# Mean squares of an encoder layer taken from token rows on ScalarE instead of from transposed x, and four late weight slices loaded ahead of the bias rows

### Which function is being tuned?

```python
def rms_norm(x, g):
    return x * lax.rsqrt(jnp.mean(x * x, axis=-1, keepdims=True) + EPS) * g

# x (1, 1024, 1024) f32; w_in (1024, 3328); 8 heads A, 8 heads B on 2 KV heads, head size 64
h = rms_norm(x, ln_g)
qa, ka, va, ga, qb, kb, vb, gb = split(h @ w_in)
qa, ka = rms_norm(qa, qn_a) * scale, rms_norm(ka, kn_a)       # per head
ya = mixture_of_dilations(qa, ka, va, rel_bias)               # banded windows, T5 bias
qb, kb = rope(rms_norm(qb, qn_b)) * scale, rope(rms_norm(kb, kn_b))
yb = gqa_dense_blocks(qb, kb, vb)                             # dense softmax over 1024 keys
y = concatenate([ya * silu(ga), yb * silu(gb)])
x = x + y @ w_out
x = x + (p @ w_ple) * sigmoid(x @ w_pgate)
```

### What was edited?

The mean squares come from the token rows themselves. All 1024 rows of x (x_rows, in the order of the core's tokens) are now an input in place of the own 128 (x_own); ScalarE issues their loads, three in stage 1 and five in stage 2, into three buffers, and squares each tile of 128 rows with an accumulated sum in steps 0 to 5 of stage 2. GpSimd's additions and TensorE's column sums are gone; VectorE scales the sums in three parts. VectorE and ScalarE do parts of steps 6 and 7 in another order, and VectorE takes the sums and norms of an item ahead of the low slices. The slices of late_ht are issued ahead of the bias rows.

```diff
-X_APART = 3
-SQUARE_ORDER = (0, 3, 1, 4, 2, 5, 6, 7)
-SQUARES = {2: (0,), 3: (3, 1), 4: (4, 2), 5: (5,), 6: (6,), 7: (7,)}
-def hybrid_layer(nc, xT, x_own, pT, ln_g, w_in, w_out, w_ple, w_pgate, rel_bias,
+ROW_BUFFERS = 3
+SQUARES = {0: (0,), 1: (1, 2), 2: (3,), 3: (4,), 4: (5,), 5: (6, 7)}
+STATS = {1: (0, 1), 4: (1, 4), 5: (4, MT + 1)}
+def hybrid_layer(nc, xT, x_rows, pT, ln_g, w_in, w_out, w_ple, w_pgate, rel_bias,
                  gains_c, ident_c, onehot_c, mask_c, cs_c, out):
...
         gates = alloc(ctx, "gates", [P, D_MODEL])
+        x_n2 = alloc(ctx, "x_rows2", [P, D_MODEL])
         small = alloc(ctx, "small", [P, 256])
...
         with ExitStack() as st:
-            xs = alloc(st, "x_apart", [P, X_APART, SEQ])
-            x_sqs = alloc(st, "x_square", [P, 2, SEQ])
-            x_acc = alloc(st, "x_squares", [P, SEQ])
+            alloc(st, "raw_1", [P, 8, 512])
+            x_n = [alloc(st, f"x_rows{i}", [P, D_MODEL]) for i in range(2)]
         with ExitStack() as st:
...
             pTr = alloc(st, "pT_split", [P, 2, 2, P], F32R)
+        xn = x_n + [x_n2]
         gT = small[:, 0:8]
...
         x_in = [sem(f"x_in{k}") for k in range(KT)]
-        x_sq, x_sum, stat_mm = sem("x_sq"), sem("x_sum"), sem("stat_mm")
+        xn_in = [sem(f"xn_in{i}") for i in range(ROW_BUFFERS)]
+        xn_sq = sem("xn_sq")
         x_first = [sem(f"x_first{i}") for i in range(2)]
...
-            if k < X_APART:
-                return xs[:, k, c0:c1]
             return hT_in[:, k, SEQ + HD + c0:SEQ + HD + c1]
...
-        def squared(eng, k):
-            eng.wait_ge(x_sq, SQUARE_ORDER.index(k) + 1)
         def slice_in(eng, s):
...
         N_ITEMS = 10
-        STAT_BANK = ps[:, 6, 0:MT + 1]
...
             sp.wait_ge(kb_norm, 1)
-            sp.dma_start(xo[:, :], x_own[:, :]).then_inc(own_in, 16)
+            sp.dma_start(xo[:, :], x_rows[0:P, :]).then_inc(own_in, 16)
...
-            for s in range(S_OUT + 8, S_OUT + IN_HT + 1):
+            for s in range(S_OUT + 8, S_OUT + IN_KB):
                 load_slice(s)
             sp.wait_ge(strip_out, 16)
-            sp.wait_ge(acc_ready, ACC_OUT)
             for h in range(BIASES):
                 load_bias(h)
-            for s in range(S_OUT + IN_HT + 1, S_OUT + IN_KB):
-                load_slice(s)
             sp.dma_start(pTs[:, :, :], pT.rearrange("(k p) t -> p k t", p=P)).then_inc(p_in, 16)
...
-            def add_squares(i):
-                gp.wait_ge(x_sq, i + 1)
-                if i >= 2:
-                    gp.wait_ge(x_sum, i - 1)
-                gp.tensor_tensor(x_acc[:, :], x_acc[:, :], x_sqs[:, i % 2, :], ALU.add).then_inc(x_sum, 1)
             def split_slice(s):
...
-            for i in range(1, KT):
-                add_squares(i)
             for s in range(S_GATES, S_VA):
...
-            def square_x(k):
-                i = SQUARE_ORDER.index(k)
-                if i >= 3:
-                    act.wait_ge(x_sum, i - 2)
-                if k == 0:
-                    act.wait_ge(x_first[1], 16)
-                act.activation(x_sqs[:, i % 2, :] if i else x_acc[:, :], x_raw(k, 0, SEQ), ACT.Square)\
-                    .then_inc(x_sq, 1)
+            def load_rows(m):
+                if m >= ROW_BUFFERS:
+                    act.wait_ge(xn_sq, m - ROW_BUFFERS + 1)
+                act.dma_start(xn[m % ROW_BUFFERS][:, :], x_rows[m * P:(m + 1) * P, :])\
+                    .then_inc(xn_in[m % ROW_BUFFERS], 16)
+            def square_rows(m):
+                act.wait_ge(xn_in[m % ROW_BUFFERS], 16 * (m // ROW_BUFFERS + 1))
+                rows = xn[m % ROW_BUFFERS][:, :]
+                act.activation(rows, rows, ACT.Square, accum_out=msx[:, m:m + 1]).then_inc(xn_sq, 1)
...
                         .then_inc(x_hi, 1)
-                    if k >= X_APART:
-                        square_x(k)
+                    if k >= KT - ROW_BUFFERS:
+                        load_rows(k - KT + ROW_BUFFERS)
                 hi_slice(s)
-                if col == KA:
-                    for apart in SQUARES.get(k, ()):
-                        if apart < X_APART:
-                            square_x(apart)
             for step in range(2):
...
                 act.wait_ge(acc_ready, ACC1 + m + 1)
-                if m == 0:
-                    act.wait_ge(x_sum, KT - 1)
                 act.activation(raw[:, m, :], ps[:, m, :], ACT.Copy).then_inc(raw_act, 1)
...
                 act.wait_ge(item_red, j + 1)
-                act.wait_ge(stat_sum, 1)
+                act.wait_ge(stat_sum, 3 if 4 <= i < TILES_A else 2 if 1 <= i < 4 else 1)
                 act.activation(ss[rows, i, :], ss[rows, i, :], ACT.Sqrt,
...
             for step in range(2 * KT):
+                for m in SQUARES.get(step, ()):
+                    square_rows(m)
                 if step == 1:
...
                     item_rooted(item_sum_at(step - 1))
-                if step == 1:
+                if step == 6:
+                    act.wait_ge(stat_sum, 3)
                     act.activation(rstd, msx, ACT.Sqrt).then_inc(x_root, 1)
...
                     kv_out()
-                    gates_out()
                 if step != 1:
...
                         hi_slice(s)
+                for m in SQUARES.get(step, ()):
+                    if m + ROW_BUFFERS < MT:
+                        load_rows(m + ROW_BUFFERS)
+                if step == KT - 1:
+                    gates_out()
                 if item_at(step) is not None:
...
                     dv.wait_ge(x_hi, k + 1 + (c if k == 0 else 1))
-                    if k >= X_APART:
-                        squared(dv, k)
...
                 dv.wait_ge(acc_ready, ACC1 + m + 1)
-                if m == 7:
-                    dv.wait_ge(x_sum, KT - 1)
                 if m == LAST_M:
...
-            def row_stats():
-                dv.wait_ge(ones_set, 1)
-                dv.wait_ge(stat_mm, 1)
-                dv.tensor_scalar(msx[0:HD, MT:], STAT_BANK[0:HD, MT:], 1.0 / D_MODEL, EPS, ALU.mult, ALU.add)
-                link(dv.tensor_scalar(msx[:, 0:MT], STAT_BANK[:, 0:MT], 1.0 / D_MODEL, EPS, ALU.mult, ALU.add))
-                dv.tensor_scalar(eps64, msx, HD * EPS, None, ALU.mult).then_inc(stat_sum, 1)
+            def row_stats(c0, c1):
+                dv.wait_ge(xn_sq, min(c1, MT))
+                if c1 > MT:
+                    link(dv.tensor_copy(msx[0:HD, MT:], msx[P - HD:, MT - 1:MT]))
+                link(dv.tensor_scalar(msx[:, c0:c1], msx[:, c0:c1], 1.0 / D_MODEL, EPS, ALU.mult, ALU.add))
+                dv.tensor_scalar(eps64[:, c0:c1], msx[:, c0:c1], HD * EPS, None, ALU.mult).then_inc(stat_sum, 1)
...
             for step in range(2 * KT):
-                for s in slices_of(step):
-                    lo_slice(s)
-                if step == 1:
-                    row_stats()
-                if step == 2:
-                    dv.wait_ge(x_root, 1)
-                    dv.reciprocal(rstd, rstd).then_inc(rstd_ready, 1)
-                    dv.wait_ge(rstd_ready, 1)
+                if step in STATS and step == 1:
+                    row_stats(*STATS[step])
                 if item_sum_at(step) is not None:
...
                     item_normed(item_sum_at(step - 1))
+                if step == 6:
+                    dv.wait_ge(x_root, 1)
+                    dv.reciprocal(rstd, rstd).then_inc(rstd_ready, 1)
+                    dv.wait_ge(rstd_ready, 1)
+                if step != KT - 1:
+                    for s in slices_of(step):
+                        lo_slice(s)
+                if step in STATS and step > 1:
+                    row_stats(*STATS[step])
                 if step == KT - 1:
                     vb_low()
+                    for s in slices_of(step):
+                        lo_slice(s)
                 if item_at(step) is not None:
...
-            def stat_sums():
-                pe.wait_ge(x_sum, KT - 1)
-                pe.wait_ge(raw_act, 4)
-                for m in range(MT + 1):
-                    t0, n = (m * P, P) if m < MT else (SEQ - HD, HD)
-                    ins = pe.matmul(STAT_BANK[0:n, m:m + 1], x_acc[:, t0:t0 + n], ones, start=True, stop=True)
-                ins.then_inc(stat_mm, 1)
             def strip(b):
...
                 elif b == 1:
-                    pe.wait_ge(stat_sum, 1)
+                    pe.wait_ge(raw_act, 4)
                 else:
...
                         strip(STRIP_STEPS[step])
-                if step == 0:
-                    stat_sums()
...
         own = order[:OWN]
-        arrays = {"xT": x[order].T, "x_own": x[own], "pT": p[own].T,
+        arrays = {"xT": x[order].T, "x_rows": x[order], "pT": p[own].T,
                   "ln_g": np.asarray(inputs["ln_g"])[0].reshape(KT, P).T}
...
         arrays["gains_c"] = np.concatenate([np.asarray(inputs[name])[0] for name in ("qn_a", "kn_a", "qn_b", "kn_b")])
```

(2 more changed lines are left out.)

### What does the profiler show before the change?

One profiled execution on the slowest core, in us unless ns is written; L12 is line 12 of the kernel. 1 busy time (PEld: TensorE's weight loads), 2 busy tenths in 40 slices (PEclk: granted clock), 3 DMA queues, 4 the chain that ended last, 5 costly groups with the idle time before them and its releaser, 6 DMA issues.

```text
span 228.0 us, 3147 instructions; the slowest of 8 cores (221.5 to 228.0 us)
## 1 busy us (share of the span) xinstructions
PE 199.2 (87%) x1079; PEld 166.0 (73%) x1079; DVE 174.2 (76%) x264; ACT 132.4 (58%) x242; POOL 86.3 (38%) x101
## 2 busy tenths in 40 slices
PE   7879185999999989985399999999993899999993
PEld 3568073788899879774377877789992799888793
DVE  5576999999593799693999988789875188567842
ACT  4479986130464568499640326589883378646740
POOL 0004995305630222035803425235628978440000
PEclk9999769799999999999599999999999599999999
DMA  7999999545481555715102133058786070548401
GB/s 155 268 300 335 308 319 249 127 120 119 129 205 54 138 141 139 178 52 153 42 12 80 47 77 111 0 94 137 176 183 221 3 212 3 145 130 256 164 34 58
DMA packets 21519, 32.34 MB, mean 142 GB/s; under 512 B 2224, under 2 KB 9136, under 8 KB 21504
## 3 DMA queue, kind: packets, MB, share of 16 engines
q1 hardware_dynamic: 21360, 32.15, 52.3%
q10 hardware_dynamic: 144, 0.00, 0.0%
HBM read 31.58 MB, written 0.57 MB: 141 GB/s over the span
## 4 chain that ended last, share of the span: by engine, by line
PE 59%; DVE 14%; DMA 12%; SPq 7%; issue 4%; ACT 3%; POOL 1%; ACTq 0%; DVEq 0%; POOLq 0%
PE ps L1209 15%; PE ps L1210 14%; PE ps L1211 14%; DVE w_low L920 6%; DMA hT_loaded<-xT_d 5%; DMA late_ht_loaded<-w_out_d 4%; SPq L590 4%; PE ps L1375 3%; PE ps L1390 3%; DVE hT L958 3%; DMA w_loaded<-w_pgate_d 3%; PE ps L1328 2%; SPq L555 2%; PE ps L1346 2%; PE ps L1347 2%
## 5 line engine op out<-in xcount | busy, mean ns | idle before, releaser
L1209 PE MATMUL ps<-w_high,hT 128*128 128x512 f32 (+1 forms) x171 | 63.7, 372 | 10.2 <-DVE w_low L920 10.2
L1210 PE MATMUL ps<-w_high,hT 128*128 128x512 f32 (+1 forms) x171 | 61.9, 362 | 0.0
L1211 PE MATMUL ps<-w_low,hT 128*128 128x512 f32 (+1 forms) x171 | 61.6, 360 | 0.0
L920 DVE TENSOR_TENSOR w_low<-w_loaded,w_high 128x512 fp32r<-128x512 f32 x57 | 47.7, 875 | 12.7 <-ACT w_high L715 12.4
L715 ACT ACTIVATE w_high<-w_loaded 128x512 fp32r<-128x512 f32 x57 | 34.1, 624 | 33.1 <-PE ps L1218 14.7
L1209 PEld LDWEIGHTS ps<-w_high,hT 128*128 128x128 f32 x171 | 33.2, 194 | 16.7 <-issue 6.5
L1211 PEld LDWEIGHTS ps<-w_low,hT 128*128 128x128 f32 x171 | 33.3, 195 | 5.3
L1210 PEld LDWEIGHTS ps<-w_high,hT 128*128 128x128 f32 x171 | 33.3, 195 | 4.6
L646 POOL CAST w_high<-w_loaded 128x512 fp32r<-128x512 f32 (+1 forms) x17 | 11.4, 668 | 59.7 <-PE ps L1211 30.5
L641 POOL TENSOR_TENSOR x_squares<-x_squares,x_square 128x1024 f32<-128x1024 f32 x7 | 18.3, 2620 | 22.6 <-ACT x_square L723 21.8
L1127 DVE TENSOR_TENSOR PT<-ps,PT 128x512 fp32r<-128x512 f32 (+1 forms) x32 | 18.4, 617 | 7.6 <-ACT PT L860 7.6
(11 more groups left out here) (205 smaller groups left out, 391.4 us busy)
## 6 DMA issues: line engine op xcount, KB each, us to landing
w_loaded<-w_in_d SPq DMA_DIRECT2D x48, 256.0 KB, 5.3
w_loaded<-w_out_d SPq DMA_DIRECT2D x13, 256.0 KB, 3.4
w_loaded<-w_pgate_d SPq DMA_DIRECT2D x13, 256.0 KB, 5.7
hT_loaded<-xT_d SPq DMA_DIRECT2D x5, 512.0 KB, 14.0
U<-strip_scratch SPq DMA_DIRECT2D x8, 216.0 KB, 7.2
x_apart<-xT_d SPq DMA_DIRECT2D x2, 512.0 KB, 8.3
w_loaded<-w_in_d SPq DMA_DIRECT2D x8, 128.0 KB, 4.1
U<-strip_scratch SPq DMA_DIRECT2D x8, 128.0 KB, 7.6
```

The lines of the kernel that those rows point to most:

```text
L920: dv.tensor_tensor(low(s), loaded(s), high(s).bitcast(F32), ALU.subtract).then_inc(w_lo_dve, 1)
L1209: pe.matmul(dst, lhs[0], rhs[0], start=first, stop=False, skip_group_check=skip)
L1210: pe.matmul(dst, lhs[1], rhs[0], start=False, stop=False, skip_group_check=skip)
L1211: return pe.matmul(dst, lhs[0], rhs[1], start=False, stop=last, skip_group_check=skip)
```

### How long did it take before?

| | |
|---|---|
| time, median of 3 runs | 229.98 us (229.47 to 231.84) |
| the profiled execution | 229.75 us, span of the slowest core 228.0 us |
| spans of the 8 cores | 221.5 to 228.0 us |
| busy: PE, DVE, ACT, POOL | 199.2, 174.2, 132.4, 86.3 us |
| granted clock of PE, 20 to 26, 26 to 32, 32 to 36, 36 to 40, 40 to 44 us | 1.00, 0.51, 0.88, 0.98, 0.60 |
| PE waits for w_low (L920) from 20 to 122 us | 8.2 us in 2 waits, longest 5.6 us |
| PE waits in its transposes (L1328) for raw (L1015), 20 to 122 us | 7.3 us in 2 waits |
| rate of the DMA, 20 to 26, 26 to 32, 32 to 36 us | 331, 309, 338 GB/s |
| one square of a block of x on ACT (L723) | 1.04 us |
| two low parts of a block of x on DVE (L958), at 42.24 us | 1.59 us |
| POOL idle for late_ht (before L646) | 5.0 us, once |
| late_ht from issue to landing | 5.8 to 11.0 us, median 8.3 us |
| the biases U from issue to landing | 4.0 to 8.5 us, median 7.4 us |

### What was predicted before the run?

TensorE should limit stage 1 but waits for VectorE, slowed by GpSimd's additions. Sum: 230.0 - 12 (stage 1) - 1.9 (column sums) - 5 (attention) + 3 (new stage 2 waits) = 214.1; predicted 214 us, range 209 to 221.

### Faster or slower?

The edit saved 6.5% of the run time.

| | before | after |
|---|---|---|
| time, median | 230.62 us (229.47 to 231.84) | 215.96 us (215.02 to 219.38) |
| ratio | | 0.935 (0.927 to 0.943) |
| span of the slowest core in the profile | 228.0 us (core 3) | 213.2 us (core 1) |
| spans of the 8 cores | 221.5 to 228.0 us | 210.3 to 213.2 us |
| busy PE, DVE, ACT, POOL | 199.2, 174.2, 132.4, 86.3 us | 194.7, 160.6, 133.6, 69.2 us |

What follows compares the result with a forecast made beforehand.

Steps and rivals of the forecast that it cites:

- Stage 1: Input projection of K and Q: without GpSimd's additions slowing VectorE, TensorE runs through from 23.5 us, ending near 51.7, not 63.7.
- 3.7 us of VectorE's work for a row block: Stage 1: VectorE needs about 3.7 us per row block of x, where TensorE needs 5.4 us.
- The 12 us: Stage 1: 12 us less, of which 8.2 are TensorE's waits and the rest matmuls at the lower clock.
- the last block of x would arrive in time: Stage 1 loads: even with 1.5 MB of token rows mixed in, it lands near 38 us, wanted near 45.
- Stage 2: Stage 2: 1.9 us off for column sums, 3 us added for new waits as ScalarE fills up.
- 1.9 us for TensorE's column sums: The column sums on TensorE go, taking 1.89 us off.
- the charge: Stage 2: 3 us added for new waits, as eight squares and five more issues bring ScalarE close to full.
- 5 us to loading the late slices ahead of the biases: Attention: late_ht slices first give about 5 us back; biases, some 1.5 us later, are still in time.

### Why the prediction held, with terms off that offset each other

**The result in one line.** The kernel went from 230.6 to 216.0 us, and most of it because GpSimd's additions no longer run beside VectorE's low slices: stage 1 of the projections ended at 51.2 to 54.4 us instead of 61.7 to 65.5, and with the additions alone put back it ended at 62.7 to 64.4 again and the kernel took 220.4 us. Two more queues of work stopped holding TensorE up: norms that stood behind low slices in VectorE's order (with the old order of stage 2 put back on VectorE and ScalarE 223.1 us), and late weight slices that GpSimd waited for behind the bias rows (with three of them put behind the biases again 223.7 us). Against it stand the new row loads, which cost about 5 us (with the three of stage 1 made narrow, 210.3 us). The forecast was 214 us with a range of 209 to 221.

**Stage 1: right in cause and in where it would end.** The prediction said that VectorE was slowed by GpSimd's additions, that without them TensorE would run through and end the stage near 51.7 instead of 63.7 us, and put nothing down to the squares on ScalarE. After the change three low slices took 1.89 us instead of 8.44, TensorE was busy without a gap at full clock from 20 us on, and on core 3, whose 63.7 us that was, the stage ended at 52.5 us. Additions put back on scratch data, with no engine waiting for them, brought three slices back to 8.48 us and the waits for w_low to 8.1 us; squares put back with VectorE's waits for them left the time at 216.3 us and the end of the stage at 51.5 to 54.6. (Its 3.7 us of VectorE's work for a row block are 3.5 by its own rows, 1.89 + 1.59, which changes nothing.) A slice beside the additions takes about 2.8 us, as long as one addition on GpSimd (16.57 / 6 = 2.8 us), which fits engines that take turns, one instruction each. The Trainium skill states in "SBUF — State Buffer", section Who interferes with whom, that a VectorE instruction with two inputs in SBUF contends with a GpSimd instruction that reads SBUF. The trace agrees: both the low slice and the addition read two tensors from SBUF, and only the presence of the addition changed.

**The 12 us were not all kept: this step failed.** The prediction checked that the last block of x would arrive in time, and stopped there. It did not follow what stands behind these blocks in the queue: the constants and the first weight slices of stage 2. In the trace after, DMA is full from 20 to 52 us, on core 1 VectorE waits for cos_sin to 49.6 us and ScalarE for a high slice to 51.4 us, and both do this ahead of the copies of raw that free TensorE's banks. So TensorE stood 3.1 us between 55 and 58 us (3.0 to 6.2 us on the eight cores) and then ran at a clock of 0.73. The first raw copy came 7.9 us earlier, not 12. With the three row loads of stage 1 cut to 64 columns the waits were 1.3 us at most and the kernel took 210.3 us: of the 12 us, about 5 went to 1.5 MB of new loads. The Trainium skill states in "DMA: Bandwidth & Descriptors", section Issuing engines are not separate DMA queues, that transfers issued by different engines interleave on the same 16 DMA engines. The trace agrees: cos_sin took 13.1 us from issue to landing before, in the median over the cores, and 15.9 us with ScalarE's row loads beside it (13.7 us with these narrow).

**Stage 2: wrong in sign.** For stage 2 the prediction took off 1.9 us for TensorE's column sums and added 3 us, because eight squares and five issues would fill ScalarE and make new waits. It took 1.3 us less by the medians, 3.0 more in its first half, where the waits of the boundary fall, and 4.3 less in the second. ScalarE did fill up (16.74 of 18 us from 78 to 96 us, 11.56 before), but TensorE was busy 18.00 of 18 us there on every core. In the run with the additions put back, where stage 2 has all its squares and its loads are in time, the first half of stage 2 took 37.6 us against 38.9 before, with 1.2 us of waits of TensorE in it: the charge stood for waits that did not come. And the prediction passed over the reordering: TensorE's transposes had waited 7.3 us for raw in the trace of before, and wait 2.9 to 4.2 us after. With the old order of both engines the kernel took 223.1 us, about 7 more; with ScalarE's part of it alone, 217.1 us. The mechanism is a queue in order: with the old order VectorE stood 5.01 us (3.92 in the kernel before) for a high slice that ScalarE made only after a table load and the gates, while a norm that was ready, and that TensorE wanted, stood behind it.

**Attention: right mechanism, term somewhat small.** The prediction gave 5 us to loading the late slices ahead of the biases. It was 6.1 us on core 3, which its rows were from and which was the slowest before, 2.7 us in the median over the cores, and about 8 us when it was undone alone. The stretch is 24.9 to 25.0 us on every core after the change and 25.0 to 31.1 us before: the cores differ in when the loads land, and the metric takes the worst one.

**The misses nearly cancel.** On core 3 the forecast was 12 us less up to stage 2, 1.1 more in stage 2 (-1.9 + 3), 5 less in the attention, 15.9 in all. Its profile shows 6.8 less up to the first raw copy, 2.2 less in stage 2, 6.1 less up to the first product with VA and 0.3 less behind it, 15.4 in all. The loads at the boundary took 5 us that were not forecast, stage 2, with its new order and without the new waits, gave 3 of them back and the attention 1: this is why 214 came close to 216, and it is luck in part, not precision.

**What the single changes leave open.** TensorE's column sums, 1.89 us, are gone from the trace; they were not tried alone. The four terms by single changes (5.0 + 7.1 + 8.2 - 5.2 = 15.1 us) and these 1.9 us come to 17, above the 15 measured, and they do not simply add: 4.3 of the 8.7 us that the additions cost up to the first raw copy came back because the loads were late anyway, and the old order cost more beside the new squares than it had before.

### What carries over to other kernels?

When a stall ahead of a full DMA queue is taken away, follow the queue past the stage: the next things behind the wanted bytes become the limit, and extra loads that hid behind the stall now have a price. In an engine's program order, put what is ready and wanted by the critical engine ahead of what waits for a third engine; a look at each wait with its neighbours in the timeline shows such pairs. And price a wait on a landing by the worst core: here it was worth 6.1 us there and 2.7 in the median.

### What did the runs show of the hardware?

Beside GpSimd's additions of 128x1024, of about 2.8 us each, one of VectorE's low slices went from 0.63 us (1.89 / 3) to 2.8 us (8.48 / 3), while beside a ScalarE at full load (6.00 of 6 us) three slices still took 1.89 us. An activation with an accumulated sum shows as two instructions, 1.06 us for 128x1024 and another 0.19 us to read the accumulator. After the gap of 3.1 us that ended at 58.1 us TensorE ran at half clock for part of the next 4 us (0.73 on the mean of 56 to 62 us; 0.50 on core 3, which had waited 3.1 us as well).
